# Value projections by pairs of weight pieces, one block of 128 tokens per tile

## The chip, the cores and the metric

The kernel runs on one core of one Trainium2 chip. The metric is the time of one execution on the device, in microseconds (us). Engines: TensorE (PE), VectorE (DVE), ScalarE (ACT), GpSimd (POOL) and SyncE (SP), which issues most DMAs.

## What is computed

Two layers of an encoder over 256 tokens of 1024 features, in float32. The parts that matter here:

```
proj = h @ w_in                                # (256, 1024) @ (1024, 3656)
qa, ka, va, qb, kb, vb, qc, kc, vc, qi, ki, wi = split(proj)      # va: 512 columns
ya = diff_attention(qa, ka, va)                # softmax maps of 4 heads times va
h = LN1(ALPHA*h + [ya | yb | yc] @ w_out)
v = mem @ xattn_wv                             # (256, 1024) @ (1024, 1024)
h = LN2(ALPHA*h + softmax(h @ wq (mem @ wk)^T) v @ wo)
h = LN3(ALPHA*h + FFN(h))                      # dense SwiGLU, then a mixture of 8 experts
```

## The kernel before

Each engine runs its own program; semaphores tie them together. The order of the work up to each feed-forward part is a hand-written list of steps, PLAN. Every engine goes through it once per layer and does its own share of each step, strictly in that order. Around the change it reads:

```
("tile", "VC", "a"), ("tile", "TA0", "v"), scores/max/exp of B0 and C0,
("tile", "VA0", "a"), ("tile", "TA1", "v"), ("tile", "TA2", "a"), scores/max/exp of B1 and C1,
("tile", "VA1", "a"), ("tile", "OA0", "v"), ("tile", "OA1", "v"), ("tile", "KX0", "a"), ...
("tile", "QX3", "a"), scores/max/exp of X0 and X1,
("tile", "VX0", "a"), ("over", 0), ("tile", "VX1", "a"), ("over", 1), ("tile", "TX0", "a"), ("tile", "TX1", "v"),
("tile", "VX2", "a"), ("tile", "TX2", "a"), ("tile", "TX3", "v"), ("tile", "VX3", "a"),
("tile", "OX0", "s"), ... ("tile", "OX3", "s"), ("acc", "WX", 0), ...
```

A tile is one bank of PSUM (128 x 512 float32) that PE fills. The letter says who copies it out: ACT ("a"), DVE ("v"), or ACT a high part and DVE a low part ("s"). Tiles take two banks in turn, so a tile can only begin when the tile two steps before has been copied out (`begin`).

Weights come in pieces of 1 MB. The order of the pieces (PIECES) is that of the steps: ... KC, VC, VA0, VA1, KX0, KX1, WO0 ... QX3, VX0, VX1, VX2, VX3, WX0 to WX3. A piece was 256 columns of a weight matrix, as 8 row tiles of 128. It passes through three places of one slot, and there are three slots (SLOTS): SP loads it into RAW as soon as DVE is done with the piece three before; ACT writes its high part to SPH (L1429 in the trace), once PE has done with the piece three before (`used`, which waits for that piece's tile); DVE writes the rest to SPL (L1718). ACT and DVE do this for piece g + 2 at the step of piece g, ACT ahead of its copy of that step's tile. PE waits for the low part of a piece (`parts`) and multiplies by three matmuls for each product, high by high, low by high and high by low (`mm3`, L769 to L771).

A value tile (`project_rows`, `rows_product`) computed 256 columns for both blocks of 128 tokens: for each block 8 row tiles of 3 matmuls, in which the block of tokens is the weight on PE and 256 columns stream. That is 48 matmuls for each piece. The T tiles are transposes (L765) of probabilities; OA (`values_a`, L1035) and OX (`values_x`, L1060) multiply them by the values. DVE scales OA0 at L1897, which frees its bank; ACT and DVE take the high and low part of OX at L1499 and L1718. DVE's step "over" scales the probabilities (L1976). ACT copies the value tiles out at L1491.

Of the kernel before, what the change touches and what calls it, by code (L numbers as in the profile page):

```python
# [19 lines left out]
P = 128  # L20
# [112 lines left out]
PIECE_AT = {name: i for i, name in enumerate(PIECES)}  # L133
PIECE = 2048
SLOTS = 3


def through(group):
# [4 lines left out]
def hybrid_encoder(nc, x, mem, w_in, lam_q1, lam_k1, lam_q2, lam_k2, diff_norm_g, rel_bias, w_out,  # L143
# [42 lines left out]
    with ExitStack() as ctx:  # L186
# [322 lines left out]
        def used(eng, g):  # L509

            layer = g >= FIRST[1]
            i = g - FIRST[layer]
            if i >= len(PIECES):
                p, part = (i - len(PIECES) + 1) // 3, (i - len(PIECES) + 1) % 3
                if i == FIRST[1] - 1:
                    eng.wait_ge(ffn_down, PAIRS)
                elif i == len(PIECES):
                    eng.wait_ge(ffn_g, 1)
                elif i == len(PIECES) + 1:
                    eng.wait_ge(ffn_u, 1)  # L520
                elif part == 0:
                    eng.wait_ge(ffn_g, p + 1)
                elif part == 1:
                    eng.wait_ge(ffn_down, p)
                else:
                    eng.wait_ge(ffn_u, p + 1)
            elif PIECES[i][0] == "W":
                acc_ready.wait(eng, layer, (0 if PIECES[i][1] == "O" else 8) + 2 * int(PIECES[i][2]) + 2)
            else:
                tile_ready.wait(eng, layer, TILE_AT[PIECES[i]] + 1)  # L530

        def cut(t, g):

# [18 lines left out]
        def _(sp):  # L552
# [13 lines left out]
            def load(slot, dst, src):  # L566
                sp.dma_start(dst, src).then_inc(raw_loaded[slot], 16)

            def layer_pieces(layer):
                where = {"QI": (w_in, C_QI), "QA": (w_in, C_QA), "KA": (w_in, C_KA), "QB": (w_in, C_QB),  # L570
                         "KB": (w_in, C_KB), "VB": (w_in, C_VB), "QC": (w_in, C_QC), "KC": (w_in, C_KC),
                         "VC": (w_in, C_VC), "VA": (w_in, C_VA), "KX": (xattn_wk, 0), "VX": (xattn_wv, 0),
                         "WO": (w_out, 0), "QX": (xattn_wq, 0), "WX": (xattn_wo, 0)}
                for i, name in enumerate(PIECES):
                    g = FIRST[layer] + i
                    if g == 2:
                        for b in range(TB):
                            sp.dma_start(E[:, b * D:(b + 1) * D], mem[0, b * P:(b + 1) * P, :]).then_inc(s_mem, 16)
                    if g >= SLOTS:
                        sp.wait_ge(lo_done, g - SLOTS + 1)  # L580
                    if name == "KI":
                        load(g % SLOTS, by_tiles(cut(RAW, g)[:, 0:KT * SMALL]), columns(w_in[layer], C_KI, SMALL))
                    else:
                        w, a = where[name[:2]]
                        a += 256 * int(name[2]) if name[2:] else 0
                        load(g % SLOTS, by_tiles(cut(RAW, g)), columns(w[layer], a, 256))
# [173 lines left out]
        def _(pe):  # L760
# [128 lines left out]
            def project_rows(name, g, XH, XL, layer):  # L889
# [3 lines left out]
                    pass  # L893
                ready(last)

            def accumulate(name, layer):

                j = int(name[2])
                if name == "WX0":
                    exp_done.wait(pe, layer, 8)  # L900

                def await_outputs(b, t):

                    if name == "WO0" and t % 4 == 0:
                        taken(f"Y{'AB'[t // 4]}{b}", layer)
                    elif name == "WX0" and b == 0 and t % 2 == 0:
                        taken(f"OX{t // 2}", layer)

                c = slice((j % 2) * 256, (j % 2) * 256 + 256)
                dsts = [PS[:, 2 * (j // 2) + b, c] for b in range(TB)]  # L910
                for last in rows_product(dsts, FIRST[layer] + PIECE_AT[name], XTH, XTL, await_outputs):
                    last.then_inc(acc_ready.sem, 1)
# [160 lines left out]
            def tile(name, layer):  # L1073
                kind, i = name[:2], int(name[-1]) if name[-1].isdigit() else 0
                g = FIRST[layer] + PIECE_AT[name] if name in PIECE_AT else None
                if kind in ("HT", "HX", "HF"):
                    turned_rows(name, layer)
                elif name == "KI":
                    if layer == 0:
                        turn_memory()  # L1080
                    project_small(g, layer)
                elif name == "WI":
                    head_weights(layer)
                elif kind == "KX":
                    project_turned(name, g, YMH, YML, layer)
                elif kind in ("QI", "QA", "KA", "QB", "KB", "QC", "KC", "QX"):
                    project_turned(name, g, XTH, XTL, layer)
                elif kind == "VX":
                    project_rows(name, g, YMH, YML, layer)
                elif kind[0] == "V":  # L1090
                    project_rows(name, g, XTH, XTL, layer)
                elif kind[0] == "T":
                    if kind == "TX":
                        turn_probs(name, f"X{i // 2}", i % 2, layer)
                    else:
                        turn_probs(name, f"{kind[1]}{min(i, 1)}", max(i - 1, 0), layer)
                elif kind == "OA":
                    values_a(i, layer)
                elif name[:3] == "OBC":
                    values_bc(i, layer)  # L1100
                elif kind == "OX":
                    values_x(i, layer)
                else:
                    turn_outputs(name, layer)
# [259 lines left out]
        def destination(name):  # L1364

            bank = tile_bank(name)
            kind, i = name[:2], int(name[-1]) if name[-1].isdigit() else 0
            two = bank.rearrange("p (m t) -> p m t", t=SEQ)
            turned = {"QI": M_QI + 2 * i, "QA": M_QA + 2 * i, "KA": M_KA + 2 * i, "QB": M_QB, "KB": M_KB,
                      "QC": M_QC, "KC": M_KC}  # L1370
            if kind in turned:
                return QK[:, turned[kind]:turned[kind] + 2, :], two
            if name == "VB":
                return VN[:, :, 512:768], two
            if name == "VC":
                return VN[:, :, 768:1024], two
            if kind == "VA":
                return VN[:, :, 256 * i:256 * (i + 1)], two
            if kind == "KX":
                return KX[:, 2 * i:2 * i + 2, :], two  # L1380
            if kind == "QX":
                return QK[:, 2 * i:2 * i + 2, :], two
            if kind == "VX":
                return VX[:, :, 256 * i:256 * (i + 1)], two
            if kind == "TX":
                return PX[:, i % 2, :, i // 2 * P:(i // 2 + 1) * P], heads(bank)
            return PTV[name], heads(bank)
# [35 lines left out]
        def _(act):  # L1423
# [98 lines left out]
            def body(layer):  # L1522
                for step in PLAN:
                    kind, name = step[0], step[1]
                    piece = f"{name}{step[2]}" if kind == "acc" else name
                    if piece in PIECE_AT:

                        g = FIRST[layer] + PIECE_AT[piece] + SLOTS - 1
                        if g < ALL:
                            split(g)  # L1530
                    if kind == "tile":
                        if name[:2] in NORM_ROW:
                            if name[2] == "0":
                                turned(name[:2], layer)
                                if name == "HT0" and layer == 0:
                                    split(1)
                                    memory()
                        elif step[2] == "a":
                            take(name, layer)
                        elif step[2] == "s":  # L1540
                            take_high(name, layer)
                    elif kind == "dots":
                        if name == 1 and layer == 0:
                            lambdas()
                        dots_ready.wait(act, layer, 2 - name)
                        a.activation(DOT[name], DOTS[name], ACT.Relu).then_inc(relu_done.sem, 1)
                    elif kind == "exp":
                        exps(name, layer)
                    elif kind == "half norm" and (name, layer) == (1, 1):

                        used(act, ALL - 3)
                        split1("a", 0)
                    elif kind == "norm" and (name, layer) == (1, 1):
                        used(act, ALL - 2)
                        split3("a", 0)
# [759 lines left out]
```

## Time and profile before

| | |
|---|---|
| Median of 3 runs | 1831.53 us (1829.72 to 1835.28) |
| The profiled execution | 1827.22 us, of which the span is 1825.0 us |
| Mean granted clock of TensorE | 0.978 |
| PE busy | 1752.5 us, 96% |
| DVE busy | 1339.4 us, 73% |
| ACT busy | 1032.1 us, 57% |
| DMA | 470.88 MB, mean 258 GB/s |

The span is the time between the first and the last instruction that the profiler saw; the execution's own time has a little around it. Busy time counts matmuls from start to modelled end, and these overlap, so a busy PE is not PE at its peak. The first 300 us and the stretch from 500 to 800 us hold the parts of the two layers that the list above orders; between them lies the dense feed-forward part, and from 820 us the mixture of experts.

### The profile page before, as it was taken

Reading aid. Unit: us, or ns where it says so; the run is one execution under the profiler, and the core shown is the slowest. Engines: PE = TensorE matmul, PEld = TensorE weight load, DVE = VectorE, ACT = ScalarE, POOL = GpSimd, SP = SyncE. Lnnn points to the kernel's source line nnn. Section 1 sums busy time; section 2 is a strip of 40 time slices with the busy share of each in tenths; the row PEclk is TensorE's granted clock in tenths of the full one; section 3 lists DMA queues with packets and bytes.
Section 4 is the critical chain, followed back from the end, with each engine's and each line's share of the span. In section 5 each row is a group of like instructions: output and inputs, shape, how many; then the busy total and the mean of one; then the engine's idle time right before and its main releaser. Section 6 shows DMA issues by size and latency. Waiting matters only on the chain.

```text
span 1825.0 us, 25458 instructions
## 1 busy us (share of the span) xinstructions
PE 1752.5 (96%) x9985; PEld 1511.0 (83%) x9985; DVE 1339.4 (73%) x1153; ACT 1032.1 (57%) x909; POOL 36.3 (2%) x73
## 2 busy tenths in 40 slices
PE   6999998999989999989999999999999999999995
PEld 6788998999887899978888888878878788788784
DVE  4655646544475456479888888888898888988984
ACT  4344434433344434438776767767677777677671
POOL 3000000000010000000000000000000000000000
PEclk9899999999998999979999999999999999999998
DMA  8342553655543335339999989999999999899982
GB/s 255 119 138 79 172 168 101 218 188 184 168 150 97 114 125 186 128 135 370 395 370 353 377 310 366 371 346 376 335 348 366 363 353 379 312 369 376 335 332 94
DMA packets 250848, 470.88 MB, mean 258 GB/s; under 512 B 9666, under 2 KB 101924, under 8 KB 250772
## 3 DMA queue, kind: packets, MB, share of 16 engines
q1 hardware_dynamic: 248436, 462.03, 71.4%
q0 software_dynamic: 2336, 7.78, 1.6%
q8 instruction: 54, 0.88, 0.2%
q14 instruction: 22, 0.18, 0.0%
HBM read 468.60 MB, written 1.06 MB: 257 GB/s over the span
## 4 chain that ended last, share of the span: by engine, by line
PE 93%; DVE 3%; ACT 2%; issue 1%; DMA 1%; SPq 0%; POOL 0%; DVEq 0%; POOLq 0%; ACTq 0%
PE PS L769 16%; PE PS L770 16%; PE PS L771 16%; PE PS L1214 11%; PE PS L1215 11%; PE PS L1219 11%; PE PS L765 3%; PE PS L1257 2%; PE PS L962 1%; PE PS L1199 1%; PE PS L1060 1%; PE PS L1009 1%; PE PS L1048 1%; ACT SPH L1429 1%; PE PS L980 0%
## 5 line engine op out<-in xcount | busy, mean ns | idle before, releaser
L1718 DVE TENSOR_TENSOR SPL<-RAW,SPH 128x2048 fp32r<-128x2048 f32 (+2 forms) x105 | 233.8, 2229 | 157.8 <-ACT SPH L1429 157.3
L1214 PE MATMUL PS<-SPH,XGH 128*128 128x512 f32 x672 | 269.8, 401 | 0.0
L1215 PE MATMUL PS<-SPL,XGH 128*128 128x512 f32 x672 | 262.3, 390 | 0.0
L1429 ACT ACTIVATE SPH<-RAW 128x2048 fp32r<-128x2048 f32 (+2 forms) x105 | 195.3, 1864 | 85.2 <-PE PS L771 76.2
L769 PE MATMUL PS<-XTH,SPH 128*128 128x256 f32 x816 | 234.4, 287 | 3.5 <-DVE XTL L1718 2.1
L770 PE MATMUL PS<-XTL,SPH 128*128 128x256 f32 x816 | 232.5, 285 | 0.0
L771 PE MATMUL PS<-XTH,SPL 128*128 128x256 f32 x816 | 232.3, 285 | 0.0
L1219 PE MATMUL PS<-SPH,XGL 128*128 128x512 f32 x672 | 180.0, 390 | 0.0
L769 PEld LDWEIGHTS PS<-XTH,SPH 128*128 128x128 f32 x816 | 158.5, 194 | 6.0 <-DVE XTL L1718 2.9
L770 PEld LDWEIGHTS PS<-XTL,SPH 128*128 128x128 f32 x816 | 158.4, 194 | 0.4
L771 PEld LDWEIGHTS PS<-XTH,SPL 128*128 128x128 f32 x816 | 158.2, 194 | 0.0
L1718 DVE TENSOR_TENSOR SPL<-R1a_flat,SPH 128x2048 fp32r<-128x2048 f32 x56 | 128.3, 2291 | 27.5 <-ACT SPH L1429 27.5
L1219 PEld LDWEIGHTS PS<-SPH,XGL 128*128 128x128 f32 x672 | 126.1, 188 | 26.6
L1215 PEld LDWEIGHTS PS<-SPL,XGH 128*128 128x128 f32 x672 | 126.4, 188 | 26.2 <-issue 1.7
L1214 PEld LDWEIGHTS PS<-SPH,XGH 128*128 128x128 f32 x672 | 126.3, 188 | 26.0 <-issue 1.7
L1718 DVE TENSOR_TENSOR SPL<-R1b_flat,SPH 128x2048 fp32r<-128x2048 f32 x56 | 128.4, 2292 | 20.2 <-ACT SPH L1429 20.1
L1718 DVE TENSOR_TENSOR S2al<-R2a,S2ah 128x2048 fp32r<-128x2048 f32 x55 | 125.8, 2287 | 12.8 <-ACT S2ah L1429 12.2
L1429 ACT ACTIVATE S3bh<-R3b 128x2048 fp32r<-128x2048 f32 x56 | 107.5, 1919 | 42.8 <-PE PS L1219 42.0
L1718 DVE TENSOR_TENSOR SPL<-R3a_flat,SPH 128x2048 fp32r<-128x2048 f32 x56 | 128.0, 2285 | 3.4 <-ACT SPH L1429 3.4
L1718 DVE TENSOR_TENSOR S2bl<-R2b,S2bh 128x2048 fp32r<-128x2048 f32 x55 | 126.0, 2290 | 6.0 <-ACT S2bh L1429 5.9
L1429 ACT ACTIVATE SPH<-R3a_flat 128x2048 fp32r<-128x2048 f32 x56 | 107.5, 1920 | 39.2 <-PE PS L1219 35.0
L1718 DVE TENSOR_TENSOR S3bl<-R3b,S3bh 128x2048 fp32r<-128x2048 f32 x56 | 127.9, 2285 | 0.0
(269 smaller groups left out, 3743.9 us busy)
## 6 DMA issues: line engine op xcount, KB each, us to landing
R1a_flat<-in_moe_w_dram SPq DMA_DIRECT2D x56, 1024.0 KB, 7.2
R1b_flat<-in_moe_w_dram SPq DMA_DIRECT2D x56, 1024.0 KB, 7.2
R3a_flat<-in_moe_w_dram SPq DMA_DIRECT2D x56, 1024.0 KB, 7.1
R3b<-in_moe_w_dram SPq DMA_DIRECT2D x56, 1024.0 KB, 7.6
R2a<-in_moe_w_dram SPq DMA_DIRECT2D x56, 1024.0 KB, 7.5
R2b<-in_moe_w_dram SPq DMA_DIRECT2D x56, 1024.0 KB, 7.7
RAW<-in_ffn_w_dram SPq DMA_DIRECT2D x33, 1024.0 KB, 5.3
RAW<-in_w_in_dram SPq DMA_DIRECT2D x28, 1024.0 KB, 5.2
```

The source lines that it names most:

```text
L765: return pe.transpose(dst, src, iden[0:n, 0:n])
L769: mm(dst, wh, xh, start=start, stop=False)
L770: mm(dst, wh, xl, start=False, stop=False)
L771: return mm(dst, wl, xh, start=False, stop=stop)
L962: mm(S, QK[r, M_QA + h, b * P:(b + 1) * P], QK[r, M_KA + h, 0:n], start=True, stop=False)
L1009: last = mm(score(f"X{b}", h), QK[:, 2 * h + c, b * P:(b + 1) * P], KX[:, 2 * h + c, :], start=(c == 0), stop=(c == 1))
L1214: mm(dst, XGH[:, t, s], WH[:, i, :], start=(t == 0), stop=False)
L1215: mm(dst, XGH[:, t, s], WL[:, i, :], start=False, stop=False)
L1219: last = mm(dst, XGL[:, t, s], WH[:, i, :], start=False, stop=(t == KT - 1))
L1257: mm(PS[:, SCATTER_BANKS[i], :], GATEDT[:, b * P:(b + 1) * P], YE[:, half * HALF:(half + 1) * HALF], start=True, stop=True).then_inc(scatt ...
L1429: return a.activation(dst, src, ACT.Copy)
L1718: return v.tensor_tensor(dst, src, hi, ALU.subtract)
```

## The change

VA0 and VA1, VX0 and VX1, VX2 and VX3 become pairs. The first piece of a pair now holds the upper 512 rows (four row tiles) of 512 columns, the second one the lower 512 rows. The first tile of a pair is token block 0 with all 512 columns, the second is block 1; each is made from both pieces, by 8 row tiles of 3 matmuls of 512 columns (`project_paired`). So the first tile waits for both pieces, both slots are held until the second tile is done (`used`), and at the step of the second piece ACT copies the tile out ahead of the split. DVE's order is as before. The copies out have the same size and other places.

```diff
+SECOND = {"VA1": "VA0", "VX1": "VX0", "VX3": "VX2"}
+PAIRED = {first: second for second, first in SECOND.items()}
@@ used
-                tile_ready.wait(eng, layer, TILE_AT[PIECES[i]] + 1)
+                tile_ready.wait(eng, layer, TILE_AT[PAIRED.get(PIECES[i], PIECES[i])] + 1)
@@ SP, layer_pieces
+                    elif name in PAIRED or name in SECOND:
+                        w, first = where[name[:2]][0], name in PAIRED
+                        rows = slice(0, HALF) if first else slice(HALF, D)
+                        dst = cut(RAW, g).rearrange("p (t n) -> p t n", t=KT // 2)
+                        a = (C_VA if name[:2] == "VA" else 0) + (HALF if name in ("VX2", "VX3") else 0)
+                        load(g % SLOTS, dst, w[layer][rows, a:a + HALF].rearrange("(t p) n -> p t n", p=P))
@@ PE
+            def project_paired(name, g, XH, XL, layer):
+
+                bank = begin(name, layer)
+                b = 1 if name in SECOND else 0
+                pieces = [[w.rearrange("p (t n) -> p t n", t=KT // 2) for w in parts(g - b + i)] for i in range(2)]
+                r = slice(b * P, (b + 1) * P)
+                for t in range(KT):
+                    WH, WL = [w[:, t % (KT // 2), :] for w in pieces[t // (KT // 2)]]
+                    last = mm3(bank, XH[:, t, r], XL[:, t, r], WH, WL, t == 0, t == KT - 1)
+                ready(last)
...
                 elif kind == "VX":
-                    project_rows(name, g, YMH, YML, layer)
+                    project_paired(name, g, YMH, YML, layer)
+                elif kind == "VA":
+                    project_paired(name, g, XTH, XTL, layer)
@@ destination
-                return VN[:, :, 256 * i:256 * (i + 1)], two
+                return VN[:, i, 0:HALF], bank
...
-                return VX[:, :, 256 * i:256 * (i + 1)], two
+                return VX[:, i % 2, HALF * (i // 2):HALF * (i // 2 + 1)], bank
@@ ACT, body
+                        if name in SECOND:
+                            take(name, layer)
                         if g < ALL:
                             split(g)
...
-                        elif step[2] == "a":
+                        elif step[2] == "a" and name not in SECOND:
                             take(name, layer)
```

## Rows read from the trace of the kernel before

**Rows 1.** The page: its header, and the chain that ended last by engine.

```profile
span 1825.0 us, 25458 instructions
...
PE 93%; DVE 3%; ACT 2%; issue 1%; DMA 1%; SPq 0%; POOL 0%; DVEq 0%; POOLq 0%; ACTq 0%
```

**Rows 2.** PE in order of time (start, length, line, shape): tile VX2, first and last.

```profile
256.68 0.38 PE L769 MATMUL PS<-SPH,YMH 128*128 128x256 f32 x1
...
262.41 0.28 PE L771 MATMUL PS<-SPH,YML 128*128 128x256 f32 x1
```

**Rows 3.** PE in order of time: a down product of 24, first and last.

```profile
343.97 0.40 PE L769 MATMUL PS<-SPH,FHH 128*128 128x512 f32 x1
...
349.21 0.39 PE L771 MATMUL PS<-SPH,FHL 128*128 128x512 f32 x1
```

**Rows 4.** ACT in order of time, VX1 and TX0 of layer 0.

```profile
250.27 1.91 ACT L1429 ACTIVATE SPH<-RAW 128x2048 fp32r<-128x2048 f32 x1
255.54 0.60 ACT L1491 ACTIVATE VX<-PS 128x512 f32<-128x512 f32 x1 [3.36 <-PE PS L771]
256.03 0.59 ACT L1491 ACTIVATE PT<-PS 128x512 f32<-128x512 f32 x1
```

**Rows 5.** DVE in order of time, the same stretch.

```profile
252.81 2.28 DVE L1718 TENSOR_TENSOR SPL<-RAW,SPH 128x2048 fp32r<-128x2048 f32 x1
...
255.22 1.22 DVE L1976 TENSOR_TENSOR E<-E,rs 128x1024 f32<-128x1024 f32 x1
```

**Rows 6.** PE in order of time, TX0 and TX1 of layer 0.

```profile
255.34 0.60 PE L765 MATMUL PS<-iden,E 128*128 128x128 f32 x4
256.28 0.63 PE L765 MATMUL PS<-iden,E 128*128 128x128 f32 x4 [0.34 <-ACT VX L1491]
```

**Rows 7.** ACT, then DVE, then PE in order of time, VX3 and OX.

```profile
263.70 1.92 ACT L1429 ACTIVATE SPH<-RAW 128x2048 fp32r<-128x2048 f32 x1
269.92 0.60 ACT L1491 ACTIVATE VX<-PS 128x512 f32<-128x512 f32 x1 [4.30 <-PE PS L771]
272.77 0.60 ACT L1499 ACTIVATE XTH<-PS 128x512 fp32r<-128x512 f32 x1 [2.26 <-PE PS L1060]
274.50 0.60 ACT L1499 ACTIVATE XTH<-PS 128x512 fp32r<-128x512 f32 x1 [1.13 <-PE PS L1060]
...
273.40 0.69 DVE L1718 TENSOR_TENSOR XTL<-PS,XTH 128x512 fp32r<-128x512 f32 x1 [5.46 <-ACT XTH L1499]
...
270.77 7.14 PE L1060 MATMUL PS<-PT,VX 128*128 128x256 f32 x32 [0.89 <-ACT VX L1491]
```

**Rows 8.** ACT, then DVE, then PE in order of time, VA0 to KX0.

```profile
130.07 0.63 ACT L1491 ACTIVATE VN<-PS 128x512 f32<-128x512 f32 x1
...
146.35 0.60 ACT L1491 ACTIVATE VN<-PS 128x512 f32<-128x512 f32 x1 [0.55 <-PE PS L771]
...
145.83 2.29 DVE L1718 TENSOR_TENSOR SPL<-RAW,SPH 128x2048 fp32r<-128x2048 f32 x1 [3.80 <-ACT SPH L1429]
148.37 0.69 DVE L1897 TENSOR_TENSOR N<-PS,rs 128x512 f32<-128x512 f32 x1 [0.24 <-PE PS L1035]
...
130.85 0.52 PE L765 MATMUL PS<-iden,E 128*128 128x128 f32 x3 [0.86 <-ACT VN L1491]
...
149.87 0.36 PE L769 MATMUL PS<-YMH,SPH 128*128 128x256 f32 x1
```

**Rows 9.** ACT in order of time, layer 1: the copies of VA1 and VX1.

```profile
637.10 0.60 ACT L1491 ACTIVATE VN<-PS 128x512 f32<-128x512 f32 x1 [0.55 <-PE PS L771]
...
746.28 0.60 ACT L1491 ACTIVATE VX<-PS 128x512 f32<-128x512 f32 x1 [3.36 <-PE PS L771]
```

**Rows 10.** Stretches: length, busy PE, PEld, DVE, ACT, POOL; granted clock, DMA, GB/s.

```profile
301.00:304.00 3.00, 0.04 (x1) 0.07 (x2) 2.68 (x7) 0.00 (x0) 1.38 (x2) 1.00 0.97 322
...
306.00:309.00 3.00, 2.52 (x12) 2.33 (x12) 2.01 (x4) 2.42 (x6) 0.00 (x0) 0.50 0.00 0
309.00:312.00 3.00, 2.27 (x19) 2.07 (x18) 3.00 (x6) 3.00 (x4) 0.00 (x0) 0.99 0.02 5
```

## The prediction

> **What bounds the kernel now.** I read the page's header and its chain first: the reader is to see that the chain that ended last is 93% TensorE (PE) in a span of 1825.0 us [rows 1]. The change touches only what PE does and what feeds it, so its worth is decided by PE's own stream and by the gaps that PE gets. Second I read single matmuls in order of time, for the spacing of the two shapes. The lengths that the records give (0.28 and 0.39 us) are latencies and overlap; only start to start counts. A tile of 48 matmuls of 256 columns has its first and last start at 256.68 and 262.41 [rows 2]. The first, behind a transposition, is 0.10 longer than the others, so the spacing is (5.73 - 0.10)/47 = 0.120 us. In the feed-forward's down product, 24 matmuls of 512 columns, the starts go from 343.97 to 349.21 [rows 3]: 5.24/23 = 0.228 us. Third I read the order on ScalarE (ACT) and VectorE (DVE) around the six tiles of a layer, since these two engines split each piece of weights into a high and a low part before PE may read it, and each runs strictly in the order of the plan.
>
> **The products.** In each of six pairs (VA, VX0/1, VX2/3, in two layers) 96 matmuls of 256 columns become 48 of 512. A tile goes from 48 x 0.120 = 5.76 to 24 x 0.228 = 5.47: 0.29 us less, for the instruction behind it and for whoever waits for its end alike (47 gaps against 23 take off 0.40, the last record ends 0.11 later). Twelve tiles: 3.5 us, if nothing else moves. Weights come as XTH/YMH tiles in both forms, and the new shape is that of rows 3, operand for operand; I take its spacing. Its bounds are 0.213 (512 columns at the full clock of 2.4 GHz) and 0.240 (twice the old one): 4.3 us more or 3.5 us less for the twelve.
>
> The Trainium skill has another figure: its page "TensorE: Matmul & The Clock Gate", section "Back-to-back issue gap", says that in a sustained stream matmuls of 512 columns come every 131 ns or so. Rows 3 have 228 here, so the trace disagrees; what it would give is a rival below.
>
> **What holds a slot longer.** Both pieces of a pair are now read until the second tile ends. There are three slots. So the split of the piece that reuses the first one's slot, which ran under the second tile, now starts when that tile is done: ACT first copies the tile out (the diff puts the copy ahead of the split), splits high, then DVE splits low. There are three such places in a layer. Hand-over costs come from rows: an ACT instruction starts 0.49 after a 0.60 one (255.54, 256.03), a split holds ACT 1.91 [rows 4], DVE 2.28 [rows 5]; DVE starts 0.03 after ACT's end (273.37, 273.40) [rows 7]; PE starts 0.14 after a copy's end (256.14, 256.28) [rows 4, 6].
>
> *VX1, where VX3's split was hidden.* Today ACT splits VX3 at 250.27, under VX1, and DVE is through at 252.81 + 2.28 = 255.09 [rows 4, 5]; PE goes from VX1 through TX0 and TX1 (255.34, 256.28) [rows 6] straight into VX2 at 256.68 [rows 2]. New: VX0 and VX1 take 0.58 less, so the copy of VX1 is at 255.54 - 0.58 = 254.96, ACT's split at 255.45 to 257.37, DVE's at 257.40 to 259.69. VX2 now needs both VX2 and VX3 before its first matmul: it starts at 259.84 instead of 256.68, +3.16. Only TX0 and TX1 (1.5 us) can hide any of the chain. Queued behind the split on DVE are the second scaling of probabilities (255.22, 1.22 us) [rows 5] and the copy of TX1: they end by 261.7, and TX2 comes at 265.3 only, so nobody waits for them.
>
> *VX3, where WX1's split was hidden* (ACT at 263.70, rows 7). VX2 and VX3 give back 0.58: the copy of VX3 moves from 269.92 to 272.50 and OX0 from 270.77 to 273.35 (+2.58). ACT's split of WX1 runs to 274.91, before it has to take OX0's high part (272.77 + 2.58 = 275.35): no loss there. DVE's low split ends at 277.23, and OX0's low part, today at 273.40, follows at 277.14 to 277.83. OX2 needs that bank. A tile of OX takes 1.73, so OX2 would start at 273.35 + 3.46 = 276.81; it starts at 277.98, +1.17. After it all runs at today's distances. The section: 3.16 - 0.58 + 1.17 = **+3.75**.
>
> *VA1, where KX1's split was hidden.* VA0's 0.29 is lost: its copy at 130.07 has no idle time before it, so ACT is late there, and PE's transposes at 130.85 wait for this copy already [rows 8]. VA1's copy moves from 146.35 to 146.06; ACT splits KX1 at 146.55 to 148.46, DVE at 148.49 to 150.78. Behind it on DVE stands the scaling of OA0 (148.37 today), which frees the bank of KX0: now 150.69 to 151.38. KX0 starts at 151.53, not at 149.87: **+1.66** with VA1's gain inside. The rest of DVE's chain (norms of OA, the splits of WO0 and WO1) is some 2.3 us later and PE 1.66, under two tiles of 5.76: I see nothing that PE meets.
>
> Layer 1 has the same distances (idle 0.55 and 3.36 before the two copies) [rows 9], so I double: 2 x (3.75 + 1.66) = **+10.8**. Bounds: if PE never met the three chains, -3.5; if TX0/TX1 hid nothing and the DVE chains were met again at TB1 and WX0, +16.
>
> **The clock.** The new gap before VX2 leaves PE idle for 3.4 us behind eight transposes (256.4 to 259.8). The nearest stretch is the one before the second norm: PE idle in 301 to 304, then a few transposes, and the granted clock is 0.50 in 306 to 309 and 0.99 after [rows 10]. So I expect PE at 1.2 GHz for some 3 us after each VX gap, partly still in the gap: between 0.8 and 1.6 us lost each, 1.2 taken, 2.4 in all. Bounds: nothing (no fall) and 5 (falls behind the gap before KX0 too).
>
> The skill's same page, section "Why this matters for your kernels", warns of such idle gaps between bursts of matmuls; rows 10 agree. By it the 2.4 belongs in the sum; without it the sum would be 10.8.
>
> **What costs nothing.** The second copy's move ahead of the split waits for the same event as the split. The loads have rows of 2 KB instead of 1 KB with the same bytes and places in SP's queue; PE and ACT wait for none of them in these stretches, as the splits are released by PE [rows 8] or ACT's own queue, and WX2's load comes up to 5 us later with a tile and more in hand. VX0's wait for VX1 and VA0's for VA1 are met: these splits run under QX3 and VC.
>
> **The sum.** 10.8 + 2.4 = +13.2 on the profiled execution's 1827.2 (span 1825.0, 2.2 around it) is 1840.4. That execution lies 4.3 under the median of the timed runs, 1831.5; on the median it is **1844.7**.
>
> **Rivals.** (A) The waits as above, but the clock holds: the idle stretch is not longer than the one in rows 10 by much, and transposes precede it. +10.8, 1842.3. (B) More stalls: half clock also behind the gap at KX0, or the late DVE queue met again. +17 to +20, 1850. For it: OA's short matmuls lie between two gaps there; against: each gap is under 2 us. (C) The waits are not met: ACT and DVE get the splits in before PE needs them, and the change is worth its products alone, -3.5, 1828. Against it: the slot is only free at the tile's end, and 4.2 us of splitting stand against 1.5 us of transposes. (D) Faster: matmuls of 512 columns stream quicker here than in the feed-forward. Ten tiles profit (VA0 doesn't); they pay for the waits from 0.2278 - 10.8/240 = 0.183 us on. Against it: none of the 24 in rows 3 is quicker, nor is their weight load another. With the skill's 131 ns of the section above, D would give 10.8 - 240 x 0.097 = -12.5, 1819. (E) The pairing is not what it says: excluded by the code, both pieces are awaited ahead of the first matmul.
>
> **Chances.** Forecast 0.55, A 0.25, B 0.08, C 0.09, D 0.03. The range 1837 to 1851 holds the forecast, A and most of B with the spread of the runs (1829.7 to 1835.3), and leaves out C and D. A measurement of this kernel can tell 0.3% (5.5 us) from no change: C falls mostly within it, D is faster. Faster 0.04, within 0.09, slower 0.87.
>
> **What would show it.** A gap of 3.3 us on PE before the first VX2 matmul, released by DVE's low split; OX2 about 1.2 late behind OX0's low part; a gap before KX0 released by DVE's scaling of OA0; 512 columns every 0.228; granted clock 0.5 behind VX2's start. I am wrong if the gap at VX2 is under 1 us, or if the spacing in the value tiles is below 0.19.

## The result, and the profile after

| | before | after |
|---|---|---|
| Median (runs) | 1830.62 us (4: 1829.67 to 1835.28) | 1848.32 us (4: 1843.13 to 1859.63) |
| Ratio, 95% interval | | 1.0102 [1.0065, 1.014] |
| Profiled span, mean granted clock | 1825.0 us, 0.978 | 1846.2 us, 0.971 |

The change makes the kernel slower by 1.0%. In a later series of runs the same kernel gave 1843.91 us (4 runs), ratio 1.0076 [1.0054, 1.0098]. The forecast, 1844.7, is 1.0072 of the 1831.5 that it started from.

The header of the page after and its chain by engine: PE carries the end as in [rows 1], with 576 instructions fewer.

```profile
span 1846.2 us, 24882 instructions
...
PE 92%; DVE 3%; ACT 2%; issue 1%; DMA 1%; SPq 0%; POOL 0%; DVEq 0%; ACTq 0%; POOLq 0%
```

The waits of PE in the kernel after (line <- releaser: us in total, times, longest). L777 to L779 are the three products of `mm3` now, L773 transposes, L1079 OX, L1054 OA.

```profile
PE PS L777 <- DVE SPL L1741: 7.3, 3, 3.5
...
PE PS L777 <- DVE N L1920: 3.2, 2, 1.6
...
PE PS L1079 <- DVE XTL L1741: 1.7, 2, 0.8
```

The first line is new: before, PE's waits for a low split on this line reach 0.3 us at the longest. Two of the three waits are VX2 of each layer, two times 3.5. The second line is KX0, two times 1.6, and the third is OX, two times 0.8.

PE after, in order of time (start, length, line, shape, idle before): VX2 with its gap, some of its first products, its last ones, and OX. These rows answer to [rows 2, 6, 7].

```profile
260.53 0.63 PE L773 MATMUL PS<-iden,E 128*128 128x128 f32 x4 [0.34 <-ACT VX L1512]
264.65 0.47 PE L777 MATMUL PS<-SPH,YMH 128*128 128x512 f32 x1 [3.50 <-DVE SPL L1741]
...
266.24 0.63 PE L779 MATMUL PS<-SPH,YML 128*128 128x512 f32 x1
266.67 0.63 PE L777 MATMUL PS<-SPH,YMH 128*128 128x512 f32 x1
...
271.38 0.39 PE L778 MATMUL PS<-SPL,YMH 128*128 128x512 f32 x1
271.60 0.40 PE L779 MATMUL PS<-SPH,YML 128*128 128x512 f32 x1
...
284.34 3.72 PE L1079 MATMUL PS<-PT,VX 128*128 128x256 f32 x16 [0.83 <-DVE XTL L1741]
```

Two spacings stand in one tile: 271.38 to 271.60 is the spacing of [rows 3] (the last dozen come every 0.229 us on the mean), 266.24 to 266.67 is 0.43.

ACT, then DVE after, the same stretch, answering to [rows 4, 5]. The split that stood at 250.27, under VX1, now stands behind the copy of VX1.

```profile
259.79 0.60 ACT L1512 ACTIVATE VX<-PS 128x512 f32<-128x512 f32 x1 [4.85 <-PE PS L779]
260.28 1.90 ACT L1450 ACTIVATE SPH<-RAW 128x2048 fp32r<-128x2048 f32 x1
...
262.22 2.29 DVE L1741 TENSOR_TENSOR SPL<-RAW,SPH 128x2048 fp32r<-128x2048 f32 x1 [4.48 <-ACT SPH L1450]
...
281.39 2.29 DVE L1741 TENSOR_TENSOR SPL<-RAW,SPH 128x2048 fp32r<-128x2048 f32 x1 [7.25 <-ACT SPH L1450]
283.60 1.28 DVE L1741 TENSOR_TENSOR XTL<-PS,XTH 128x512 fp32r<-128x512 f32 x2
```

Copy, high split, low split, product: 259.79, 260.28, 262.22, 264.65, a chain in a straight line. The last two rows are the OX case: WX1's low split stands in front of the low parts of OX0 and OX1, and OX2 waits 0.83 us for the bank of OX0.

VA1 to KX0 after (ACT, DVE, then PE), answering to [rows 8].

```profile
149.29 0.60 ACT L1512 ACTIVATE VN<-PS 128x512 f32<-128x512 f32 x1 [2.10 <-PE PS L779]
149.79 3.70 ACT L1450 ACTIVATE SPH<-RAW 128x2048 fp32r<-128x2048 f32 x2
...
151.72 2.29 DVE L1741 TENSOR_TENSOR SPL<-RAW,SPH 128x2048 fp32r<-128x2048 f32 x1 [6.49 <-ACT SPH L1450]
153.93 0.68 DVE L1920 TENSOR_TENSOR N<-PS,rs 128x512 f32<-128x512 f32 x1
...
134.04 0.63 PE L773 MATMUL PS<-iden,E 128*128 128x128 f32 x4 [1.11 <-ACT VN L1512]
...
154.67 0.39 PE L777 MATMUL PS<-YMH,SPH 128*128 128x256 f32 x1 [1.61 <-DVE N L1920]
```

Stretches after (length, busy PE, PEld, DVE, ACT, POOL; granted clock, DMA share, GB/s), answering to [rows 10]: the gap before VX2 of layer 0, the first part of that tile, its last part, then layer 1 from 1.1 us before VX2's first product on.

```profile
260.00:265.00 5.00, 1.17 (x8) 0.75 (x7) 2.75 (x3) 4.47 (x4) 0.00 (x0) 1.00 0.16 55
265.00:269.00 4.00, 4.00 (x12) 3.15 (x11) 3.65 (x3) 0.00 (x0) 0.00 (x0) 0.57 0.76 259
269.00:272.00 3.00, 3.00 (x15) 2.40 (x15) 0.00 (x0) 0.00 (x0) 0.00 (x0) 1.00 0.74 216
...
764.00:770.00 6.00, 4.87 (x12) 3.83 (x13) 5.10 (x5) 0.95 (x1) 0.00 (x0) 0.50 0.54 175
```

Behind the gap PE works at 1.2 GHz though it is busy the whole time: 12 products in 4 us, against 15 in 3 us afterwards.

Where the 21 us of the two profiles arise, read as the shift of ACT's copies of the same tile, of the norm's own instructions in the last line (after less before), each line less the one before it:

| stretch | layer 0 | layer 1 |
|---|---|---|
| start to VB (no changed instruction runs) | +3.19 | +1.27 (from OX) |
| VC to KX0 | +1.62 | +1.60 |
| KX0 to KX3 (nothing changed) | +0.01 | +1.54 |
| KX3 to VX1 | -0.58 | -0.57 |
| VX1 to VX2 | +5.06 | +6.00 |
| VX2 to VX3 | -0.27 | -0.26 |
| VX3 to the norm behind OX | +1.12 | +1.11 |

The sum is 20.84. The 6.0 us in the stretches that the change doesn't touch (3.19 + 1.27 + 1.54) are the clock's, except for 0.4 that is there before the first projection tile. In layer 0, PE runs at 1.2 GHz for 20.5 us (67.5 to 88.0) where the profile of before has 13.7 (70.2 to 83.8). Here are the same 7 us of the kernel after, then of the kernel before.

```profile
80.00:87.00 7.00, 7.00 (x24) 4.61 (x24) 2.81 (x3) 0.00 (x0) 0.00 (x0) 0.50 0.00 0
```

```profile
80.00:87.00 7.00, 7.00 (x42) 6.20 (x42) 5.20 (x6) 0.00 (x0) 0.00 (x0) 0.73 0.01 2
```

### The profile page after: what moved, and what is told of

It is laid out like the page before. It is cut to its first block, busy times and chain, and to the rows that moved or that the text cites. A ratio compares the mean times of both kernels' runs of the same rounds, so it can differ in the third digit from the quotient of the medians.

```text
span 1846.2 us, 24882 instructions
## 1 busy us (share of the span) xinstructions
PE 1762.0 (95%) x9697; PEld 1504.3 (81%) x9697; DVE 1338.7 (73%) x1153; ACT 1031.7 (56%) x909; POOL 36.3 (2%) x73
## 4 chain that ended last, share of the span: by engine, by line
PE 92%; DVE 3%; ACT 2%; issue 1%; DMA 1%; SPq 0%; POOL 0%; DVEq 0%; ACTq 0%; POOLq 0%
PE PS L777 16%; PE PS L778 16%; PE PS L779 16%; PE PS L1235 11%; PE PS L1236 11%; PE PS L1240 11%; PE PS L773 3%; PE PS L1278 2%; PE PS L981 1%; ACT SPH L1450 1%; DVE SPL L1741 1%; PE PS L1220 1%; PE PS L1028 1%; PE PS L1067 1%; PE PS L999 0%
## 5 line engine op out<-in xcount | busy, mean ns | idle before, releaser
L777 PE MATMUL PS<-XTH,SPH 128*128 128x256 f32 x816 | 235.5, 289 | 2.9 <-DVE XTL L1741 1.3
L779 PE MATMUL PS<-XTH,SPL 128*128 128x256 f32 x816 | 233.3, 286 | 0.0
L777 PEld LDWEIGHTS PS<-XTH,SPH 128*128 128x128 f32 x816 | 159.6, 196 | 5.3 <-DVE XTL L1741 2.0
L779 PEld LDWEIGHTS PS<-XTH,SPL 128*128 128x128 f32 x816 | 159.4, 195 | 0.0
```

What stands on the lines that cost most here:

```text
L777: mm(dst, wh, xh, start=start, stop=False)
L779: return mm(dst, wl, xh, start=False, stop=stop)
```

## The experiments

Shifts are those of the same copies against the profile of before; ratios are against runs of the kernel before in the same series.

**One pair alone.** Only VA0/VA1 paired, or only the four VX.

```diff
-SECOND = {"VA1": "VA0", "VX1": "VX0", "VX3": "VX2"}
+SECOND = {"VA1": "VA0"}                    # va_only
+SECOND = {"VX1": "VX0", "VX3": "VX2"}      # vx_only
```

> Only VA0/VA1 are paired; VX0 to VX3 as before. Theory 1 (late splits: PE loses 1.66 us a layer at KX0, 3.75 at VX): the distance from VA0's copy to KX0's copy grows by 1.6 in both layers, VX to OX is as before, no half clock within VX2; +3.3 us over the kernel before in the sum, so 0.1 to 0.4% with what the clock does elsewhere. Theory 2 (the changed kernel is slow because its granted clock is at half more often anywhere, whatever the waits): the loss stays near +10 or more, since the start of the program is the changed one's.

> Only the VX pairs; VA as before. Theory 1: +3.75 us a layer from waits at VX2 and OX2, and 0.8 to 2.8 a layer where the clock falls to half in or behind the gap before VX2: +9 to +13 over the kernel before. Theory 2: no difference in kind from the VA-only kernel; both near half of the changed kernel's loss.

Measured: VA alone 1833.99 us (10 runs), ratio 1.0031 [1.0007, 1.0054]. It costs 1.60 and 1.61 us between VC and KX0 in the two layers, and 0.00 at every VX tile. VX alone 1843.03 us (5 runs), 1.0056 [1.0036, 1.0076], with 0.00 between VC and KX0 in layer 0 (in layer 1 +0.90 behind a stretch at 1.2 GHz from 624.8 on), +4.88 and +5.93 between VX1 and VX2, +1.1 behind VX3. The waits belong to their own pairs and add up; the wait before VX2 is the larger part. KX0 in the kernel with VA alone (PE in order of time) waits exactly as in the whole change:

```profile
151.80 0.39 PE L777 MATMUL PS<-YMH,SPH 128*128 128x256 f32 x1 [1.61 <-DVE N L1920]
```

**Narrow products in the paired order.** The pairing as it is, each tile by two halves of 256 columns.

```diff
-                for t in range(KT):
-                    WH, WL = [w[:, t % (KT // 2), :] for w in pieces[t // (KT // 2)]]
-                    last = mm3(bank, XH[:, t, r], XL[:, t, r], WH, WL, t == 0, t == KT - 1)
+                for c in (slice(0, 256), slice(256, 512)):
+                    for t in range(KT):
+                        WH, WL = [w[:, t % (KT // 2), c] for w in pieces[t // (KT // 2)]]
+                        last = mm3(bank[:, c], XH[:, t, r], XL[:, t, r], WH, WL, t == 0, t == KT - 1)
```

> The changed kernel, but each paired tile is made by 48 matmuls of 256 columns (two halves of 512) from the same two pieces: the waits stay, the wide matmul goes. Theory 1 and the spacings 0.120 and 0.228: 0.29 us more for each of the ten tiles that PE waits on, +2.9 us over the changed kernel. Rival (a wide matmul in the value tiles costs more than in the feed-forward): equal to or faster than the changed kernel.

Measured: 1848.38 us (4 runs), ratio 1.0094 [1.0067, 1.0121]. By the time alone this can't be told from the whole change (1.0102). The trace can: each step of -0.26 to -0.31 us that the change has at VA1, VX0, VX1 and VX3 is 0.00 in it, and the waits stay (3.5, 1.6). So the shape of 512 columns gives 0.26 to 0.31 us per tile.

**The gap filled.** Fourteen products of 512 columns, which nobody reads, in PE's program ahead of VX2, behind the exponentials of X0.

```diff
+                if name == "VX2":
+                    exp_done.wait(pe, layer, GROUPS.index("X0") + 1)
+                    wide = YMH[:, 0:2, :].rearrange("p m t -> p (m t)")
+                    for i in range(14):
+                        mm(PS[:, 4, :], YMH[:, i % KT, 0:P], wide, start=True, stop=True)
                 bank = begin(name, layer)
```

> The changed kernel with 14 matmuls of 512 columns into an unused PSUM bank ahead of VX2, 3.2 us of PE work inside the gap of 3.5 us; their product is thrown away. If the clock falls because of this idle gap: full clock all through VX2 in both layers, VX2's tile 5.5 us long instead of 7.4 and more, 2 to 4.5 us less than the changed kernel in these two stretches. If the clock falls there for another reason: half clock in or right behind VX2 as before, and no gain; if the gap were shorter than read, the fillers delay VX2.

Measured: 1843.29 us (6 runs), ratio 1.007 [1.0048, 1.0091]. PE at the gap (order of time), then the same stretch by the granted clock:

```profile
260.13 0.63 PE L773 MATMUL PS<-iden,E 128*128 128x128 f32 x4 [0.34 <-ACT VX L1517]
260.52 3.46 PE L910 MATMUL PS<-YMH 128*128 128x512 f32 x14
264.26 0.47 PE L777 MATMUL PS<-SPH,YMH 128*128 128x512 f32 x1 [0.28 <-DVE SPL L1746]
```

```profile
263.00:266.00 3.00, 2.71 (x13) 1.94 (x12) 2.97 (x5) 1.08 (x1) 0.00 (x0) 1.00 0.20 53
266.00:270.00 4.00, 4.00 (x20) 3.27 (x19) 2.26 (x2) 0.00 (x0) 0.00 (x0) 1.00 0.72 250
```

The kernel after has the same two stretches at 0.91 and 0.64:

```profile
263.00:266.00 3.00, 1.35 (x5) 1.15 (x6) 2.96 (x4) 1.47 (x1) 0.00 (x0) 0.91 0.10 28
266.00:270.00 4.00, 4.00 (x13) 3.11 (x12) 2.65 (x2) 0.00 (x0) 0.00 (x0) 0.64 0.76 252
```

The step from VX1 to VX2 is 3.45 in both layers, where the change has 5.06 and 6.00. That is the wait without the clock. What lies above it is the clock: 1.61 and 2.55. The products that nobody reads cost nothing here and get this back in the trace. The times (1843.3 against 1848.3 and 1843.9) don't settle it.

**DVE's queue.** The low split of KX1 goes behind the scaling of OA0, that of WX1 behind OX0 (queue) or OX3 (queue2).

```diff
-                        if g < ALL:
+                        if name in ("VA1", "VX3"):
+                            later = g
+                        elif g < ALL:
                             split(g)
...
+                            if name == "OA0":
+                                split(later)
...
+                            if name == "OX0":        # queue2: "OX3"
+                                split(later)
```

> The changed kernel, but DVE makes the low part of KX1 behind its scaling and norms of OA0, and that of WX1 behind OX0's low part, instead of ahead of them. Theory (what holds KX0 and OX2 is DVE's queue, not the slot): no gap of 1.6 us before KX0, OA0 scaled some 2.3 us sooner, OX2 right behind OX1; 1.9 and 1.1 us less for each layer, 6 us less than the changed kernel; the wait at VX2 stays at 3.5 us. Rival (PE waits there for the pieces themselves): the gaps stay or move to KX1 and WX1, no gain.

> As the kernel with DVE's two splits moved, but WX1's low part is made behind OX3's low part, not OX0's. In that kernel the wait at OX had moved from OX2 to OX3 (0.8 us, OX1's low part stood behind the split), and only the one at KX0 was gone. Theory (any bank of OX must not stand behind a split on DVE): no gap within OX, 1.1 us less a layer from VX3's copy to the second norm; KX0 as there, 1.9 less. Rival (WX1 is then late, or ACT's split holds OX0's high part): the 1.1 us comes back within OX or at WX1.

Measured: queue 1842.53 us (5 runs), ratio 1.006 [1.0044, 1.0075]; queue2 1845.73 us (4 runs), 1.0069 [1.0045, 1.0093]. The gap before KX0 is gone in both: the step from VA1 to KX0 is +0.01 and +0.02, where the change has +1.88, and PE has no wait for the scaling any more. At OX the first try missed: the wait only moved. DVE, then PE of queue:

```profile
289.18 0.69 DVE L1741 TENSOR_TENSOR XTL<-PS,XTH 128x512 fp32r<-128x512 f32 x1 [8.32 <-ACT XTH L1520]
289.79 2.28 DVE L1741 TENSOR_TENSOR SPL<-RAW,SPH 128x2048 fp32r<-128x2048 f32 x1
291.99 1.34 DVE L1741 TENSOR_TENSOR XTL<-PS,XTH 128x512 fp32r<-128x512 f32 x2
...
292.73 1.99 PE L1079 MATMUL PS<-PT,VX 128*128 128x256 f32 x8 [0.76 <-DVE XTL L1741]
```

The split now delays OX1's low part, and OX3 waits 0.76 where OX2 had waited 0.83: a tile takes 1.73 and a split 2.28, so by these lengths it would meet somebody at any place inside OX (only the two places were run). Behind OX3 it meets nobody (0.02 and -0.01 us). Both waits are thus DVE's order, as the prediction had it. Of the 6 us forecast the steps give back 3.8 in queue and 5.9 in queue2. The times of queue and queue2 can't be told from each other, nor well from the change: the profile of queue2 has a stretch of 17.1 us at half clock at 631.8 that costs it 7.4, and queue has one at 136.1.

**Pieces given back half-way.** VX0 and VX1 run together, in two banks: both blocks of tokens by the upper piece, then both by the lower one. The upper piece's slot is free half-way, and ACT makes the high parts of both VX2 and VX3 at the step of VX0, ahead of both copies.

```diff
+            def project_halved(name, g, XH, XL, layer):
+                second = PAIRED[name]
+                banks = [begin(name, layer), None]
+                for half in range(2):
+                    WH, WL = [w.rearrange("p (t n) -> p t n", t=KT // 2) for w in parts(g + half)]
+                    for b in range(2):
...
+                        for i in range(KT // 2):
+                            t = half * (KT // 2) + i
+                            last = mm3(banks[b], XH[:, t, r], XL[:, t, r], WH[:, i, :], WL[:, i, :],
+                                       t == 0, t == KT - 1)
+                        if half:
+                            ready(last)
+                    if not half:
+                        last.then_inc(half_read.sem, 1)
@@ used
+            elif PIECES[i] in HALVED:
+                half_read.wait(eng, layer, HALVED.index(PIECES[i]) + 1)
@@ ACT, body
-                        if g < ALL:
+                        if g < ALL and SECOND.get(name) not in HALVED:
                             split(g)
+                        if name in HALVED:
+                            split(g + 1)
```

> The changed kernel, but VX0 and VX1 are computed together in two banks: the upper four row tiles for both blocks, then the lower four for both. So the first piece's slot is free after 24 of the 48 matmuls, 5.5 us before VX1 ends, and ACT splits VX3 then, ahead of both copies. Theory (what PE waits for at VX2 is the slot that is held to the end of the pair): the split chain of 4.2 us ends before VX1 does, no gap at VX2, no half clock there; 3.3 us and what the clock costs (1.6 and 2.6) less for each layer, 8 to 11 less than the changed kernel. Rival (the chain is late for another reason, ACT's copies or DVE's scaling of probabilities): a gap of over 1 us stays at VX2.

Measured: 1836.68 us (10 runs), ratio 1.0047 [1.0029, 1.0064]. ACT, then PE of this kernel:

```profile
262.00 1.92 ACT L1477 ACTIVATE SPH<-RAW 128x2048 fp32r<-128x2048 f32 x1 [0.34 <-PE PS L783]
...
268.12 0.63 PE L777 MATMUL PS<-iden,E 128*128 128x128 f32 x4 [0.34 <-ACT VX L1539]
268.52 0.50 PE L781 MATMUL PS<-SPH,YMH 128*128 128x512 f32 x1
```

VX3's high split stands at 262.00, under the second half of the tiles, and VX2 follows the transposes at once. The stretch from KX3 to VX2's copy is 0.87 and 0.83 us shorter than before the change, where the change made it 4.5 and 5.4 longer, and no half clock follows. The products are still of 512 columns. So it is the slot held to the end of the pair, with the split that has to wait for it, and not the shape, that cost the 3.5.

The waits that this kernel keeps (VA, OX) add up to 3.2 us, 0.17%, less than its interval. Its profile has 7.4 us of clock at VA1 of layer 0 (a stretch of 17.1 us at 1.2 GHz from 134.5 on, as queue and queue2 have) and 1.5 before KX2.

**The order of the steps alone.** The kernel before with VA1 right behind VA0, and VX2, VX3 behind TX3.

```diff
-    ("tile", "VA0", "a"), ("tile", "TA1", "v"), ("tile", "TA2", "a"),
+    ("tile", "VA0", "a"), ("tile", "VA1", "a"), ("tile", "TA1", "v"), ("tile", "TA2", "a"),
...
-    ("tile", "VA1", "a"), ("tile", "OA0", "v"), ("tile", "OA1", "v"),
+    ("tile", "OA0", "v"), ("tile", "OA1", "v"),
...
-    ("tile", "TX0", "a"), ("tile", "TX1", "v"), ("tile", "VX2", "a"), ("tile", "TX2", "a"), ("tile", "TX3", "v"),
-    ("tile", "VX3", "a"),
+    ("tile", "TX0", "a"), ("tile", "TX1", "v"), ("tile", "TX2", "a"), ("tile", "TX3", "v"),
+    ("tile", "VX2", "a"), ("tile", "VX3", "a"),
```

> The kernel before with nothing but the order of the tiles of the halved kernel: VA1 right behind VA0, VX2 and VX3 behind TX3; value tiles still 48 matmuls of 256 columns from one piece. Theory (the halved kernel gains 2.2 us a layer at VA and 0.8 at VX; the wide matmuls bring 0.58 of the one and 1.16 of the other, the rest is the order, which lets ACT's late copy of VA0 hide behind VA1): VA0 to KX0 shorter by 1.6, VX to OX longer by 0.3 to 0.4, so 1.2 us a layer, 2.5 in all less than the kernel before, and 3.5 more than the halved one. Rival (all of the gain is the wide matmuls' and their slots'): no difference from the kernel before.

**All three pairs by halves, in that order.** It is the kernel of the last experiment but one with `HALVED = ["VA0", "VX0", "VX2"]` and the plan above.

> All three pairs computed by halves in two banks; the tiles of a pair follow each other in the plan (VA1 right behind VA0; VX2, VX3 behind TX3). Theory: all three waits are gone, and the wide matmuls' 0.29 us a tile shows: 15 to 22 us less than the changed kernel, and 1 to 4 us less than the kernel before (-3.5 for the products, up to 1.5 given back where transposes now wait for copies). Rival (pairs cost more than their products bring even without the held slot): slower than before.

Measured: order alone 1827.76 us (12 runs), ratio 0.9988 [0.9977, 0.9999]; all by halves 1823.91 us (5 runs), ratio 0.9962 [0.9949, 0.9976]. The order alone is some 2 us faster than the kernel before, only just clear of the noise; by halves it is 7.0. That is more than the 1 to 4 forecast for the halves, since their sum left out what the order gives.

From VC to KX0 the order gives 1.62 us in layer 0. In layer 1 it gives 0.22; 0.93 of what is missing arises under a stretch at 1.2 GHz ahead of VA0's copy. From KX3 to VX3 the order costs 0.04, not the 0.3 to 0.4 forecast. By halves it is 2.2 at VA and 0.8 from KX3 to VX3, in each layer. So of 3.0 us a layer, 1.6 come from the order (read in layer 0) and 1.4 from the 512 columns, whose gain now reaches the end. PE with all by halves at VA1's end, then at OA and KX0:

```profile
136.52 0.60 PE L777 MATMUL PS<-iden,E 128*128 128x128 f32 x4
137.46 0.63 PE L777 MATMUL PS<-iden,E 128*128 128x128 f32 x4 [0.34 <-ACT VN L1539]
...
147.02 2.84 PE L1077 MATMUL PS<-VN,PT 128*128 128x128 f32 x24
149.62 0.36 PE L781 MATMUL PS<-YMH,SPH 128*128 128x256 f32 x1
```

Against [rows 8] the wait for VA0's copy is 0.34 instead of 0.86, and OA has no wait for VA1's copy (0.89 before); the kernel with the order alone shows the same two. They are 1.41 of the order's 1.62. KX0 has no wait either.

**Both kernels again.**

> The kernel before, unchanged, for a second profile. If the extra half-clock time of the changed kernel ahead of its first changed instruction (3.2 us at VB, 20.5 us of half clock from 67.5 on against 13.7) is luck of where the clock's steps fall, this one may show 17 or 20.5 us there too, and differs from the first profile by up to 3.5 us at VB; if it is a property of the changed program, it shows 13.7 again.

> The changed kernel, unchanged, again. Its waits should be the same to a tenth (3.5 at VX2, 1.6 at KX0, 0.8 at OX2, each in both layers); the clock's stretches at half should fall elsewhere, with half clock behind the gap at VX2 in both layers again; +13 to +19 us over the kernel before.

Measured: the kernel before, not a line changed, 1835.08 us in its profiled run, 7.84 later at the last norm than its first profile, in five steps (+1.38, +1.1, +1.3, +2.45, +1.50), each with stretches at 1.2 GHz that are longer or that the first profile doesn't have. Here is one where it had none:

```profile
617.00:624.00 7.00, 7.00 (x34) 6.34 (x33) 1.62 (x4) 3.25 (x17) 0.00 (x0) 0.53 0.00 0
```

```profile
617.00:624.00 7.00, 6.15 (x45) 5.05 (x43) 2.89 (x2) 5.04 (x16) 0.00 (x0) 1.00 0.01 2
```

The first is the repeat, the second the profile that the prediction rests on. The kernel after again: its waits are the same to a tenth (7.3, 3.2), and VX1 to VX2 is +5.06 and +5.03, so the clock costs 1.6 there each time in this profile. The expectation for the times, +13 to +19, was met with +13.9 (1.0076).

## Why the prediction was right

**The waits.** Right, each in its place and by the engine named:

| step of the prediction | forecast | measured |
|---|---|---|
| VX2's start, VX0 and VX1's gain inside | +3.16 | +3.14 (264.65 - 256.68, less the shift of 4.83 at KX3) |
| VX2 and VX3's products | -0.58 | -0.55 |
| OX behind the split of WX1 | +1.17 | +1.12, +1.11 |
| KX0, VA1's gain inside | +1.66 | +1.60 (154.67 - 149.87, less 3.20) |
| two layers | +10.8 | +10.6 |

That the steps came out to a tenth is due to their kind: a chain of instructions in a row, each with a duration from a row, with nothing free to slide between them. The 0.55 is VX3's 0.27 and VX2's 0.28; for VX2, where the clock disturbs the reading, it is the time from its first product to its copy, 6.05 before and 5.77 in the kernel with the gap filled. VA0's gain was lost as forecast: the wait for its copy grew from 0.86 to 1.11.

**The clock.** The mechanism was right, the term mis-sized: "1.2 taken, 2.4 in all". It measured 1.61 and 2.55 (4.2 in all) in the first profile, 1.61 and 1.58 (3.2) in the second. Four variants have the open gap too. Over all twelve gaps, less the 3.45 of the filled one (3.74 for the narrow products), the clock costs 1.2 to 1.6 us where the stretch at 1.2 GHz is 3.4 us long (five times), and 2.5 to 2.7 where it is 6.8 (seven times). The filled gap shows that this is the idle stretch's doing.

The step that was too small is "some 3 us" at 1.2 GHz, "partly still in the gap": in the first profile all 3.4 us of layer 0 and 5.5 of the 6.8 of layer 1 lay under VX2's products, where each 0.228 becomes 0.43. The prediction took its size from [rows 10], where a few transposes follow the gap. The trace of before has a case much more like the new one, and it was overlooked. PE idles 2.67 us there, then comes a tile of 512 columns (PE in order of time, some of its rows):

```profile
493.86 0.77 PE L769 MATMUL PS<-SPH,FHH 128*128 128x512 f32 x1 [2.67 <-DVE FHL L1718]
...
495.28 0.63 PE L769 MATMUL PS<-SPH,FHH 128*128 128x512 f32 x1
495.71 0.63 PE L770 MATMUL PS<-SPL,FHH 128*128 128x512 f32 x1
...
496.92 0.40 PE L770 MATMUL PS<-SPL,FHH 128*128 128x512 f32 x1
```

Seven spacings take 3.06 us instead of the 1.60 of [rows 3]: some 1.4 us lost (an estimate from these rows), nearly all of it under the products. In the second profile of the unchanged kernel the stretch at 1.2 GHz behind this same gap is 6.8 us long instead of 3.4, and 1.1 more is lost.

The Trainium skill's page "TensorE: Matmul & The Clock Gate", section "Back-to-back issue gap", gives N/1.2 ns between products while the clock is low, 427 for 512 columns; 266.24 to 266.67 agrees. Its sustained 131 ns at full clock isn't met: the last dozen products of VX2 come every 0.229 us, as in [rows 3].

**The rest.** 10.6 + 4.2 of the profiled 20.84 are the change's. The other 6.0 arise where nothing was changed, and the unchanged kernel shows as much from one profile to another. So the profiled execution came out 7.6 above the +13.2 of the forecast: 1.8 by the clock term, 6.0 by what the sum didn't hold, -0.2 by the waits.

In the times the forecast is 1.0072 and the measured ratios are 1.0102 and 1.0076; the forecast lies in both intervals, and so does 14.8 us, 1.0081. The first median, 1848.3, lies nearer to rival B's 1850 than to the forecast's 1844.7, and the second, 1843.9, between it and A's 1842.3. That the number held is thus in part due to a range of 14 us; the traces tell these apart, not the times.

Whether the change has a lasting extra cost of the clock isn't settled, and there is a sign of one. Queue, queue2 and the kernel with VX0 and VX1 by halves each have, in one layer, a stretch of 17.1 us at 1.2 GHz that reaches from the scores ahead of VA1 beyond it and costs 7.4 us. These are three of the eight profiles of kernels that pair VA in the old order of steps; the other five profiles have none there. The kernel before took at most 1836.5 us in all its 53 runs, while two of the ten with VA alone took 1843.6 and 1851.2, and one of the four first runs of the change 1859.6. What starts such a stretch wasn't traced.

**The rivals.** A (the clock holds) is wrong in every profile in which the gap before VX2 is open: at each of the twelve gaps a stretch at 1.2 GHz begins within 1.4 us of its end. B (more stalls) fell in the form in which it was told: PE has no new wait at TB1 or WX0, and in none of the six profiles with the gap before KX0 (the change twice, narrow, VA alone, gap filled, VX by halves) does a half clock begin within 15 us behind it. The losses at VA1 above lie ahead of that gap. C fell by the 3.5 us gap. D fell by the spacing.

## What to carry to other kernels

- Before work is regrouped to get larger products, ask what each input's slot must wait for: here 0.58 us a pair was gained, and 3.5 lost at one of them because a piece was read to the end of the pair. When both outputs of a pair are built side by side instead, the first input is free half-way, and the same products pay (1.4 us a layer here).
- An engine that follows a written order passes a late piece on to whoever stands behind it; move the split behind those who are awaited, and past all of them. Behind only the first of them, the wait moved on by one place (0.83 at OX2 became 0.76 at OX3).
- Price an idle gap of PE of a few us with what follows it at half clock as well (here 1.2 to 2.7 us on top of 3.5). Take the price from a gap in the trace that is followed by the same kind of products. And compare stages, not whole profiles, where differences are under 0.5%.

## What the runs showed of the hardware

- The granted clock is not a property of the program alone. Two profiles of the kernel before differ by 7.8 us of 1825. Three of the five steps lie at the short products of the scores (64 rows, and bf16 masks of 128 columns) or at the tile that follows them: PE is busy there in both profiles, at 1.2 GHz in one and at 2.4 in the other, or longer at 1.2 in one. The first of these stretches is 17.1 us long in the repeat and 13.7 in the first profile. Another step lies behind the idle 2.67 us at 491, and one at 672, behind products of 64 columns and transposes with idle 0.3 to 0.7 us between them. The Trainium skill, page "TensorE: Matmul & The Clock Gate", section "What's actually happening", says that the slow start of a kernel varies from run to run and counts under 1% of a span. The 0.4% here agrees in size, though it arises at 617 us too and not at the start alone.
- An idle stretch of PE of 2.67 us (up to 493.86 in the kernel before) was followed by 3.4 us at 1.2 GHz in one profile and by 6.8 in another, under products of 512 columns that came every 0.43 us.
- Fourteen products of 512 columns into a bank free at that time held the clock at 1.00 across a gap of 3.5 us behind which it otherwise fell to 0.50. How few would do wasn't tried.
